# DeltaNet's and GLA's outputs of the last token tile, computed with states as the moving operand

### Which function is being tuned?

```python
def _gdn_step(S, inp):
    ...
    qk = jnp.einsum('bhtd,bhsd->bhts', q, k) * dec_incl
    o = jnp.exp(gc)[..., None] * jnp.einsum('bhtd,bhde->bhte', q, S) + jnp.einsum('bhts,bhse->bhte', qk, u)
    ...
def _gla_step(S, inp):
    ...
    o = jnp.einsum('bhts,bhse->bhte', att, v) + jnp.einsum('bhtd,bhde->bhte', q * jnp.exp(bc), S)
```

### Which lines change?

For the last tile, the output is computed with tokens on partitions: the queries of each head, multiplied by a 0/1 mask for each of the nine segments (the prompt and eight sequences), are the weights (`wtm`, 48 columns for a segment), and the states move with 128 columns. The result is copied from PSUM to `oT` by ScalarE, and a product with the identity turns it back to the transposed layout. For DeltaNet, the first two tiles' products of heads 0 and 1 stand before the wait for the last tile's `u`; GLA's scaled queries and keys are formed later on VectorE.

```diff
+        oT = carve(dring, 4992, 512)
...
# TensorE, DeltaNet
-                pe.wait_ge(*at("g_ua", i + 1))
-                pe.wait_ge(*at("g_ue", i + 1))
                 if i < 2:
+                    pe.wait_ge(*at("g_ua", i + 1))
+                    pe.wait_ge(*at("g_ue", i + 1))
...
-            for b, h in enumerate(range(H)):
-                for i, (a, n) in enumerate(TILES):
-                    mm(PS[:, b, a:a + n], ug[0:n, i, 128 * h:128 * h + 128], attg[0:n, h, a:a + n], start=i == 0, stop=False)
+            def g_chunks(h):
+                for i, (a, n) in enumerate(TILES[:2]):
+                    mm(PS[:, h, a:a + n], ug[0:n, i, 128 * h:128 * h + 128], attg[0:n, h, a:a + n], start=i == 0, stop=False)
                     if i == 1:
-                        mm(PS[:, b, a:a + n], sg[:, 0, h, :], qe[:, h, a:a + n], start=False, stop=False)
-                mm(PS[:, b, 256:TP], sg[:, 1, h, :], qe[:, h, 256:TP], start=False, stop=False)
-                for b_ in range(NB):
-                    last = mm(PS[:, b, TP + 4 * b_:TP + 4 * b_ + 4], stA[:, 4 * b_ + h, :], qe[:, h, TP + 4 * b_:TP + 4 * b_ + 4],
-                              start=False, stop=b_ == NB - 1)
-                last.then_inc(s("g_o"), 1)
+                        mm(PS[:, h, a:a + n], sg[:, 0, h, :], qe[:, h, a:a + n], start=False, stop=False)
+
+            g_chunks(0)
+            g_chunks(1)
+            pe.wait_ge(*at("g_ua", 3))
+            pe.wait_ge(*at("g_ue", 3))
+
+            for h in range(H):
+                o = PS[0:R2, 4 + h // 2, 128 * h:128 * h + 128]
+                mm(o, attg[0:R2, h, 256:T], ug[0:R2, 2, 128 * h:128 * h + 128], start=True, stop=False)
+                pe.wait_ge(*at("g_wq", h + 1))
+                mm(o, wtm[:, h, 0, :], sg[:, 1, h, :], start=False, stop=False)
+                for b in range(NB):
+                    last = mm(o, wtm[:, h, 1 + b, :], stA[:, 4 * b + h, :], start=False, stop=b == NB - 1)
+                if h % 2 == 1:
+                    last.then_inc(s("g_ot"), 1)
+            g_chunks(2)
+            g_chunks(3)
+            for h in range(H):
+                if h % 2 == 0:
+                    pe.wait_ge(*at("g_otT", h // 2 + 1))
+                mm(PS[:, h, 256:T], oT[0:R2, 128 * h:128 * h + 128], ident[0:R2, 0:R2], start=False, stop=True).then_inc(s("g_o"), 1)
...
# TensorE, GLA
             for h in range(H):
+                o, p = PS[0:R2, (7, 3)[h // 2], 128 * h:128 * h + 128], h // 2
+                mm(o, attl[0:R2, h, 256:T], vtl[0:R2, 2, 128 * h:128 * h + 128], start=True, stop=False)
+                pe.wait_ge(*at("l_wq", h + 1))
+                for b in range(NB):
+                    mm(o, wtm[:, h, 1 + b, :], stG[:, 2 * b + p, :], start=False, stop=False)
                 if h % 2 == 0:
-                    pe.wait_ge(*at("l_sc", h // 2 + 1))
-                r, p = slice(64 * (h % 2), 64 * (h % 2) + 64), h // 2
-                for i in (2, 0, 1):
+                    pe.wait_ge(*at("l_sc", p + 1))
+                last = mm(o, wtm[:, h, 0, :], sc[:, 3, p, :], start=False, stop=True)
+                if h % 2 == 1:
+                    last.then_inc(s("l_ot"), 1)
+            for h in range(H):
+                p = h // 2
+                for i in (0, 1):
                     a, n = TILES[i]
-                    mm(PS[:, h, a:a + n], vtl[0:n, i, 128 * h:128 * h + 128], attl[0:n, h, a:a + n], start=i == 2, stop=False)
-                for c in range(1, 5):
-                    n = 64 if c < 4 else PR2
-                    mm(PS[:, h, 64 * c:64 * c + n], sc[:, c - 1, p, :], q2[:, h, 64 * c:64 * c + n], start=False, stop=False)
-                for b in range(NB):
-                    last = mm(PS[:, h, TP + 4 * b:TP + 4 * b + 4], stG[:, 2 * b + p, :], q2[:, h, TP + 4 * b:TP + 4 * b + 4],
-                              start=False, stop=b == NB - 1)
-                last.then_inc(s("l_o"), 1)
+                    mm(PS[:, h, a:a + n], vtl[0:n, i, 128 * h:128 * h + 128], attl[0:n, h, a:a + n], start=i == 0, stop=False)
+                for c in range(1, 4):
+                    mm(PS[:, h, 64 * c:64 * c + 64], sc[:, c - 1, p, :], q2[:, h, 64 * c:64 * c + 64], start=False, stop=False)
+                if h % 2 == 0:
+                    pe.wait_ge(*at("l_otT", p + 1))
+                mm(PS[:, h, 256:T], oT[0:R2, 128 * h:128 * h + 128], ident[0:R2, 0:R2], start=False, stop=True).then_inc(s("l_o"), 1)
...
# ScalarE
+            def turned(p, banks):
+                for j in range(2):
+                    act.wait_ge(*at(p + "ot", j + 1))
+                    A(oT[0:R2, 256 * j:256 * j + 256], PS[0:R2, banks[j], 256 * j:256 * j + 256], COPY).then_inc(s(p + "otT"), 1)
...
             A(cb_, cb_, LN, bias=1.0).then_inc(s("l_lse"), 1)
+            turned("g_", (4, 5))
             act.wait_ge(*at("l_x", 1))
...
             x_hi("out", 0, mix, at("g_out", 1))
+            turned("l_", (7, 3))
...
# VectorE
+            def by_sequence(p, q):
+                for h in range(H):
+                    TT(wtm[:, h], q[:, h:h + 1, 256:T].to_broadcast([128, SEGS, R2]),
+                       const(C1, "seg9").rearrange("p (a b) -> p a b", a=SEGS), MUL).then_inc(s(p + "wq"), 1)
...
                 last.then_inc(s("l_x"), 1)
+
+            def gla_scaled():
                 dve.wait_ge(*at("l_e", 1))
...
+            by_sequence("g_", qe)
             gla_decays()
...
-            norm("g_", 0, 12, "gdn", rms=True, prepare=lambda: g_update(0))
+            norm("g_", 0, 12, "gdn", rms=True, prepare=lambda: (g_update(0), gla_scaled()))
...
             last.then_inc(s("g_pst"), 1)
+            dve.wait_ge(*at("g_ot", 2))
+            dve.wait_ge(*at("l_dqk", 1))
+            by_sequence("l_", q2)
```

More of the change, by code:

```diff
@@ L134, in build @@
         "gather0": [("st_rp", 16), ("xg_ld0", 96)], "gather1": [("st_mp", 16), ("xg_ld1", 96)],
+        "turn_pe": [("g_ot", 2), ("l_ot", 2)], "turn_act": [("g_otT", 2), ("l_otT", 2)], "seg_dve": [("g_wq", 4), ("l_wq", 4)],
         "o_store0": [("ld_gdn", 48), ("st_o0", 96)], "o_store1": [("st_conv", 16), ("st_o1", 96)],
```

### Where does the old version spend its time?

How to read it: one execution, slowest core, us unless ns; L and a number is a source line. 1 busy time by engine, 2 the same in 40 slices (tenths; PEclk the granted TensorE clock), 3 DMA queues, 4 the chain that set the end, 5 groups by cost and what they waited for, 6 DMA issues and landing times.

```text
span 1525.1 us, 18528 instructions
## 1 busy us (share of the span) xinstructions
PE 1434.8 (94%) x7968; PEld 1235.2 (81%) x7968; DVE 978.2 (64%) x940; ACT 745.2 (49%) x622; POOL 241.7 (16%) x166
## 2 busy tenths in 40 slices
PE   7999999999999989998988977999999999999994
PEld 6898887899999778997776846888888888888882
DVE  4433466554454667752445466688888889788886
ACT  4434322432332566411313335667776777776771
POOL 0210303000000001000322040000000003266571
PEclk9999997999999988998656988999999999999997
DMA  7432634636424122211041637899999995400003
GB/s 261 141 97 83 233 97 132 206 121 193 149 84 145 32 77 90 88 43 56 11 134 61 220 103 302 321 381 376 369 394 376 389 380 215 155 25 15 15 15 98
DMA packets 80890, 254.81 MB, mean 167 GB/s; under 512 B 11568, under 2 KB 47700, under 8 KB 68008
## 3 DMA queue, kind: packets, MB, share of 16 engines
q1 hardware_dynamic: 66008, 224.53, 40.3%
q0 software_dynamic: 14800, 29.10, 6.1%
HBM read 306.09 MB, written 16.70 MB: 212 GB/s over the span
## 4 chain that ended last, share of the span: by engine, by line
PE 81%; DVE 8%; ACT 5%; DMA 4%; issue 2%; POOL 0%; POOLq 0%; SPq 0%; DVEq 0%; ACTq 0%
PE PS L613 11%; PE PS L615 10%; PE PS L614 10%; PE PS L1285 7%; PE PS L1287 7%; PE PS L1290 7%; PE PS L1312 3%; PE PS L1308 3%; PE PS L1309 3%; PE PS L593 3%; DMA u_raw<-in_w_moe 2%; PE PS L1017 2%; PE PS L678 1%; PE PS L1191 1%; PE PS L1128 1%
## 5 line engine op out<-in xcount | busy, mean ns | idle before, releaser
L2522 DVE TENSOR_TENSOR u_lo<-u_raw,u_hi 128x2816 fp32r<-128x2816 f32 x144 | 442.6, 3090 | 104.7 <-ACT u_hi L1671 104.3
L1671 ACT ACTIVATE u_hi<-u_raw 128x2816 fp32r<-128x2816 f32 x144 | 368.2, 2562 | 161.8 <-DMA u_raw<-in_w_moe 110.7
L613 PE MATMUL PS<-x_in_hi,p_hi 128*128 128x304 f32 x480 | 158.8, 331 | 10.5 <-DVE x_in_lo L1912 10.4
L614 PE MATMUL PS<-x_in_lo,p_hi 128*128 128x304 f32 x480 | 149.1, 311 | 0.0
L615 PE MATMUL PS<-x_in_hi,p_lo 128*128 128x304 f32 x480 | 148.9, 310 | 0.0
L1285 PE MATMUL PS<-u_hi,xg_hi 128*128 128x512 f32 x576 | 141.1, 377 | 4.9 <-DVE xg_lo L2604 2.5
L1287 PE MATMUL PS<-u_hi,xg_lo 128*128 128x512 f32 x576 | 141.4, 377 | 0.0
L1290 PE MATMUL PS<-u_lo,xg_hi 128*128 128x512 f32 x576 | 140.4, 375 | 0.0
L613 PE MATMUL PS<-x_out_hi,w_parts 128*128 128x304 f32 x416 | 127.9, 308 | 4.5 <-DVE x_out_lo L1912 4.5
L1858 POOL DMA_INDIRECT u_raw<-in_w_moe,wpick x48 | 116.3, 2423 | 98.3 <-PE PS L1290 72.4
L615 PE MATMUL PS<-x_out_hi,w_parts 128*128 128x304 f32 x416 | 127.0, 305 | 0.0
(11 more groups left out here) (548 smaller groups left out, 2545.3 us busy)
## 6 DMA issues: line engine op xcount, KB each, us to landing
u_raw<-in_w_moe SPq DMA_DIRECT2D x96, 1408.0 KB, 8.4
p_raw<-in_w_first SPq DMA_DIRECT2D x40, 512.0 KB, 3.5
p_raw<-in_w_second SPq DMA_DIRECT2D x28, 512.0 KB, 3.5
dring<-in_ffn_w_down SPq DMA_DIRECT2D x8, 1408.0 KB, 6.8
wring<-in_ffn_w_gate SPq DMA_DIRECT2D x9, 1024.0 KB, 5.5
wring<-in_ffn_w_up SPq DMA_DIRECT2D x9, 1024.0 KB, 8.6
wring<-in_w_out SPq DMA_DIRECT2D x2, 2048.0 KB, 7.6
o_rows<-zT POOLq DMA_DIRECT2D x6, 512.0 KB, 6.2
```

The lines of the kernel that those rows point to most:

```text
L613: mm(out, w[0], x[0], start=start, stop=False)
L614: mm(out, w[0], x[1], start=False, stop=False)
L1671: A(uhi[n % HIS][:], uraw[n % RAW][:], COPY).then_inc(s("u_hi"), 1)
L2522: TT(ulo[n % RAW][:], uraw[n % RAW][:], uhi[n % HIS][:].bitcast(F32), SUB).then_inc(s("u_lo"), 1)
```

### How fast was the old version?

| | |
|---|---|
| median of three runs | 1527.8 us (1527.34 to 1529.89) |
| the profiled execution's own time | 1526.92 us |
| its span | 1525.1 us |
| TensorE busy | 1434.8 us (94%), mean granted clock 0.939 |
| VectorE busy | 978.2 us (64%) |
| ScalarE busy | 745.2 us (49%) |
| chain that ended last | TensorE 81%, VectorE 8%, ScalarE 5%, DMA 4% |
| L1191 and L1128 in that chain | 1% of the span each |

### What was predicted before the run?

The prediction took both output stages to be bound by TensorE's instructions, not columns, with the gain coming through the clock. DeltaNet 10, GLA 10 and mean products 2 gave some 22 us, so 1505 us, between 1498 and 1515.

### What happened to the run time?

New time over old: 0.9848, so faster.

| | before | after |
|---|---|---|
| median | 1528.85 us (4 runs, 1527.34 to 1536.52) | 1506.64 us (4 runs, 1504.42 to 1510.67) |
| profiled execution | 1526.92 us | 1508.46 us |
| its span | 1525.1 us | 1506.6 us |
| TensorE busy, granted clock | 1434.8 us, 0.939 | 1421.1 us, 0.95 |
| VectorE, ScalarE busy | 978.2 us, 745.2 us | 993.0 us, 746.6 us |

The ratio is 0.9848, with an interval of 0.9807 to 0.9889: the change saves about 22 us, and between 17 and 30. Against 13 more runs of the kernel before, taken beside the experiments (median 1527.38 us), it saves 20.7 us. The two profiled spans differ by 18.5 us.

What follows compares the result with a forecast made beforehand.

Steps and rivals of the forecast that it cites:

- The passes rise in number, so the gain must come through the clock.: Both output loops: passes rise from 104 to 112 (DeltaNet) and 120 to 128 (GLA); a pass falls from 0.22 to 0.12 us.
- The clock stays up while full columns stream, and has fallen in the four-column passes.: TensorE in both output loops: assumed full columns keep the clock up; four-column passes run at granted clock 0.50.
- DeltaNet's stage saves 10 us.: DeltaNet's output loop, 22.4 us: 112 passes take 13.4 us, chunk products fill 1.51 us of waiting; about 10 us saved.
- GLA's stage, 128 passes of 0.12 us and 3 us until the clock has risen, saves 10 us.: GLA's output loop, 26.3 us: 15.4 us of passes plus some 3 us of clock rise; about 10 us saved.
- GLA's scaled products, moved into VectorE's wait, cost at most 1 us, and the mean products behind DeltaNet win 1 us.: Between the output loops: 5.6 us of scaled products enter 4.82 us of waiting; mean products perhaps save 1 us.
- The mean products behind GLA save 2 us.: Mean products behind GLA's output loop: 2 us saved.
- Together 22 us, all of it passed through to the end.: Whole kernel: 10 + 10 + 2, some 22 us, passed through because the expert stage's loads start when the mixer releases its buffers.

Runs made afterwards that it cites:

- DeltaNet alone: DeltaNet's outputs in the new form, GLA's outputs as in the kernel before; 1523.47 us, ratio 0.997 against the kernel before.
- GLA alone: GLA's outputs in the new form, DeltaNet's outputs and the place of GLA's scaled products as in the kernel before; 1514.5 us, ratio 0.9917.

### Why was the prediction right, and which of its terms were off?

The main cause of the gain is TensorE's clock in the two output stages. Before, the granted clock fell to 0.50 in the first products behind a wait (of 1.5 us in DeltaNet's stage, of 2.0 us in GLA's), and while the four-column products ran it did not rise again, although TensorE was busy all the time: DeltaNet's output stage ran at a mean of 0.57, GLA's at 0.54. With 128 columns moving they ran at 1.00 and 0.91, and shrank from 23.9 to 13.9 us and from 28.2 to 17.6 us although there are eight passes more in each. Shown by experiment: the kernel before with nothing changed but four moving columns widened to 128, states still as weights and the waits still there, took 1506.9 us, against 1506.6 us for the change and 1527.4 us for the kernel before. And at half clock the new form wins nothing: a block of 16 passes of it took 3.62 us at 0.50, the four-column passes 3.55 us.

- *"The passes rise in number, so the gain must come through the clock."* Right. The Trainium skill, "TensorE: Matmul & The Clock Gate", section "What's actually happening", describes two levels, 1.2 and 2.4 GHz, and says that the low one is the default, which activity releases. The two levels are in this trace, as 0.50 and 1.00; that an engine can be busy in every slice of the profile and still be at the low one is what the rows of the kernel before show.
- *The clock stays up while full columns stream, and has fallen in the four-column passes.* The second half describes the kernel before, but not how the clock fell there: in GLA's stage it fell at about 784.7 us, before the first four-column pass at 787.0 us. The first half holds only in part: with the old form widened to 128 columns and its waits kept, the clock still fell to 0.50 in DeltaNet's first head and was back at 1.00 from 732 us, in the second. What the runs show is that with 128 columns the clock came back and with four it did not; on 48-column weights, four moving columns also saw it fall with no wait ahead. So the waits that the change removed have a share in the gain: with 128 columns and the waits kept DeltaNet's stage saved 7.7 of the 10.0 us, and GLA's 8.5 of the 10.6 us. What brought the clock down behind the waits stays open.
- *DeltaNet's stage saves 10 us.* It saved 10.0 us in its own stage.
- *GLA's stage, 128 passes of 0.12 us and 3 us until the clock has risen, saves 10 us.* It saved 10.6 us, with two sizes off that partly cancel. With GLA's outputs alone changed, the stage ran at 1.00 throughout and took 16.1 us, not 15.4. In the change it began at 0.50 and took 17.6 us, so the low clock at its start cost 1.4 us, not 3: the first block of 16 passes took 3.13 us, the others 1.95 us.
- *GLA's scaled products, moved into VectorE's wait, cost at most 1 us, and the mean products behind DeltaNet win 1 us.* The scaled products cost nothing: behind them VectorE still waited 1.5 us for ScalarE. But the mean products lost 0.7 us, and the whole stretch between the two output stages became 2.6 us longer, where the sum of 22 us had left it as it was. This is the term that was wrong. The chain of waits of the changed kernel (start us, length us, engine and tile, line):

```profile
735.50 0.60 ACT wring L1669
736.10 0.60 ACT proj L1670
736.70 0.60 ACT wring L1671
737.30 1.07 ACT zT L1673
...
738.39 1.22 ACT zT L1675
...
739.66 4.43 PE PS L725 x8
...
749.32 3.60 DVE mix L2062 x4
```

VectorE's four gate products took 3.60 us where they took 1.87 us before; one of them was held up beside a GpSimd product. That is 1.7 of the 2.6 us. The mean products took 4.42 us, all at half clock, against 3.69 us before, behind 2.0 us in which TensorE stood idle. That idle time has its cause in ScalarE's exponentials for GLA, which used to run under the long output stage: now TensorE's last product of the stage ends at 735.6 us, and the copy of its result waits for them until 737.3 us. They add nothing to the stretch as it was, since the mean products start 4.2 us into it, against 4.1 us before; but TensorE's products ahead of them took 2.2 us at the full clock in place of 4.2 us at half, and the wait for ScalarE used that up.

- *The mean products behind GLA save 2 us.* The first did, 2.31 us against 4.40 us, but the second ran longer (3.63 against 2.31 us), and 1.0 us was left at the projection.
- *Together 22 us, all of it passed through to the end.* The stages of the profiled executions give 19.1 us, 3 us less than the sum, and nearly all of it arrives: the two profiled spans differ by 18.5 us. The medians differ by 22.2 us, with an interval of 17 to 30 us, and by 20.7 us against 13 more runs of the kernel before. That the median came so near the sum is partly chance: those 13 runs lie between 1522.8 and 1533.9 us, and in the two profiled executions the code ahead of these stages, which is the same in both, took 1.5 us less after the change, and the code behind them 2.1 us more.

What the prediction did not see is that the two halves are worth unequal amounts: 3.9 us for DeltaNet alone, 12.9 us for GLA alone, against 20.7 us for both by the same runs of the kernel before. DeltaNet's 10 us were partly given back before GLA and, where GLA was left as it was, again behind it. Nor did it ask what the 48-column weights are worth by themselves: with four columns moving on them the kernel took 1510.2 us although GLA's outputs ran at 0.50 throughout, so a second road led to most of the gain.

### What carries over to other kernels?

Where TensorE is busy but the profile's clock column stands at half, look at what its passes move and at the waits ahead of them. Here a load of 128 weight columns to move four was the case to look for: moving 128 in their place brought the clock back and made the stage faster, and so did making the states the moving operand. Count passes, and price them at the clock of the stretch that they will run in: the same block took 1.91 us at 1.00 and 3.62 us at 0.50. And when a stage is shortened by half, look at what ran in its shadow on the other engines: here ScalarE's exponentials kept TensorE waiting for 2.0 us, and a GpSimd product held a gate product on the path for 1.7 us.

### What did the runs show of the hardware that was not expected?

A VectorE product can be held for as long as several GpSimd products run. The changed kernel's views of two VectorE lines, and its timelines of the held product and of GpSimd (a line: durations in ns, least, median and greatest, then the first and last start; the timeline: start us, length us):

```profile
L2459 DVE TENSOR_TENSOR stB<-wring,cst x4: 596/598/5987, 761.2 to 768.2; 128x432 f32<-128x432 f32 x4
```

```profile
L2062 DVE SCALAR_TENSOR_TENSOR mix<-zT,vec,proj x8: 524/529/2265, 749.3 to 806.6; 128x304 f32<-128x304 f32 x8
```

```profile
762.28 5.99 DVE L2459 TENSOR_TENSOR stB<-wring,cst 128x432 f32<-128x432 f32 x1
```

```profile
748.30 2.95 POOL L1845 TENSOR_TENSOR dring<-dring,cst 48x1152 f32<-48x1152 f32 x1 [7.45 <-PE PS L1160]
...
762.61 1.05 POOL L1858 TENSOR_TENSOR dring<-arena,cst 48x512 f32<-48x512 f32 x1
763.61 4.18 POOL L1864 TENSOR_TENSOR dring<-arena,cst 48x1152 f32<-48x1152 f32 x2
```

One of the masked queries' four products for GLA took 5.99 us in place of 0.60 us while GpSimd formed three products from 762.61 to 767.79 us; VectorE's next instruction started at 768.7 us. One gate product took 2.27 us in place of 0.53 us beside GpSimd's product of 748.30 to 751.25 us. The first cost nothing, since TensorE had other products to run until then; the second lay on the path. The Trainium skill, "SBUF — State Buffer", section "SBUF: two separate sides", states that VectorE and GpSimd share a pair of ports as an exclusive lock, which the instruction that starts first has for its whole length, and that a VectorE instruction with two SBUF inputs blocks fully against a GpSimd instruction that reads SBUF. The trace agrees with the block, by the 5.99 us. It does not show that the first to start has the lock: VectorE's product is recorded from 762.28 us, GpSimd's first only from 762.61 us, while beside the gate products GpSimd's had started first. No run here took either side away.

Also unexpected was how short a pass can be with few columns on both sides: 0.05 us at the full clock with 48 weight columns and four moving. The Trainium skill, "TensorE: Matmul & The Clock Gate", section "LDWEIGHTS (loading the stationary operand)", says that a weight load's time goes by its columns. The runs agree in direction: at half clock a four-column pass took 0.22 us with 128 weight columns and 0.09 us with 48.
